# Router and shared expert in single precision, shared weights loaded ahead, context turned before the fourth latent tile

### What is the reference?

```python
def even_mixer(a, ac, w_in, ...):              # a: 512 tokens, ac: 256 context tokens
    u_a, cq, ckv, kr = split_even(a @ w_in)
...
    uc_kv = ac @ w_in[:, IN_A + Q_LORA:]
...
def moe_ffn(h, router_w, router_bias, w_gate, w_up, w_down, sw_gate, sw_up, sw_down):
    scores = jax.nn.sigmoid(h @ router_w)      # 64 experts
    sel = scores + router_bias                 # 4 of 8 groups, then 6 experts for each token
...
    routed = ...                               # blocks of 128 rows of one expert, D_EXPERT = 256
    shared = (jax.nn.silu(h @ sw_gate) * (h @ sw_up)) @ sw_down     # D_SHARED = 256
    return routed + shared
```

### Which lines change?

`fT` holds the turned rows once, in float32: ScalarE copies the first half of each tile from PSUM, VectorE the second. Router and shared expert multiply float32 tiles directly, one product instead of three, and the cutting of their weights and hidden rows goes. The shared weights have a place of their own, `ws`, in the memory of `wl`, and are loaded from the start of the residual on, ahead of the wait for the mixer's last product. The first routed expert's weights no longer wait for the cutting of the shared ones. In layer 0's mixer `rows_turned(1)` stands ahead of the fourth token tile. Counters follow, and two semaphores for swapped weights become one (lines for semaphores are left out below).

```diff
         wh = mm("wh", [P, 3, UNIT], f32r)
+        rf = region()
+        ws = rf.enter_context(nc.sbuf_tensor("ws", [P, 3, UNIT], f32))
+        rf.close()
         wl = mm("wl", [P, 3, UNIT], f32r)
...
         rf = region()
-        fTl = rf.enter_context(nc.sbuf_tensor("fTl", [P, KC, N], f32r))
+        gap_f = rf.enter_context(nc.sbuf_tensor("gap_f", [P, KC, N], f32))
         rf.close()
...
         rf = region()
-        fTh = rf.enter_context(nc.sbuf_tensor("fTh", [P, KC, N], f32r))
+        fT = rf.enter_context(nc.sbuf_tensor("fT", [P, KC, N], f32))
         rf.close()
...
         rw = rf.enter_context(nc.sbuf_tensor("rw", [P, KC, EXPERTS], f32))
-        rwh = rf.enter_context(nc.sbuf_tensor("rwh", [P, KC, EXPERTS], f32r))
-        rwl = rf.enter_context(nc.sbuf_tensor("rwl", [P, KC, EXPERTS], f32r))
         rf.close()
         sg = mm("sg", [P, 2, DE])
+        rf = region()
+        hT = rf.enter_context(nc.sbuf_tensor("hT", [P, 2, 2, P], f32))
+        rf.close()
         hTh = mm("hTh", [P, 2, 2, P], f32r)
...
             def arrived(self, b, i, u):
-                return (16 if u == 2 else 32) * (i + self.off + 1 + (self.l + 1 if b == 0 else 0))
+                return (16 if u == 2 else 32) * (i + self.off + 1)
             def shared_arrived(self, u):
-                return (16 if u == 2 else 32) * (self.off + self.l + 1)
+                return (16 if u == 2 else 32) * (self.l + 1)
             def split(self, b, i, u):
-                return (self.l + 1) + self.n(b, i) + 1 if u == 2 else 2 * (self.l + 1) + 2 * self.n(b, i) + u + 1
-            def shared_split(self, u):
-                return self.l + 2 * self.off + 1 if u == 2 else 2 * self.l + 4 * self.off + u + 1
+                return self.n(b, i) + 1 if u == 2 else 2 * self.n(b, i) + u + 1
+            def expert_block(self, b, i):
+                return self.n(b, i) + 1
...
-                def half(r, name, j, u, src):
-                    sp.dma_start(raw(r)[:, j * (UNIT // 2):(j + 1) * (UNIT // 2)].rearrange("p (k n) -> p k n", n=DE),
-                                 src.rearrange("(p k) n -> p k n", k=KC)[:, u * KC // 2:(u + 1) * KC // 2, :]).then_inc(s[f"w_in{r}"], 16)
-                sp.wait_ge(y_ps, 2 * TT * (l + 1))
+                def half(name, j, u, src):
+                    sp.dma_start(ws[:, u, j * (UNIT // 2):(j + 1) * (UNIT // 2)].rearrange("p (k n) -> p k n", n=DE),
+                                 src.rearrange("(p k) n -> p k n", k=KC)[:, u * KC // 2:(u + 1) * KC // 2, :]).then_inc(s[f"sh_in{u}"], 16)
...
                     for j, name in enumerate(("sh_w_gate", "sh_w_up")):
-                        half(u, name, j, u, a[name][l])
-                sp.dma_start(raw(2), a["sh_w_down"][l].rearrange("(p j) n -> p (j n)", j=2)).then_inc(s["w_in2"], 16)
+                        half(name, j, u, a[name][l])
+                sp.dma_start(ws[:, 2, :], a["sh_w_down"][l].rearrange("(p j) n -> p (j n)", j=2)).then_inc(s["sh_in2"], 16)
+                sp.wait_ge(y_ps, 2 * TT * (l + 1))
                 for t in range(TT):
...
                         sp.wait_ge(s["w_d" if u == 2 else "w_gu"], cn.split(b, i - 1, u))
-                    elif b == 0:
-                        sp.wait_ge(s["w_d" if u == 2 else "w_gu"], cn.shared_split(u))
-                    elif u:
+                    elif b and u:
                         sp.wait_ge(s["gu"], cn.tile(TT - 1))
...
             for t in range(TT + TC):
+                if t == TT - 1:
+                    rows_turned(1)
                 if t == TT:
-                    rows_turned(1)
                     pe.wait_ge(t_out, 3 * KC)
...
                 if t >= 2:
-                    pe.wait_ge(s["fT_out"], at(l, "fT_out", 2 * (t - 1)))
+                    pe.wait_ge(s["fT_act"], at(l, "fT_act", t - 1))
+                    pe.wait_ge(s["fT_dve"], at(l, "fT_dve", t - 1))
                 for g in range(2):
...
                 if half == 0:
-                    pe.wait_ge(s["rw_lo"], at(l, "rw_lo", 1))
-                pe.wait_ge(s["fT_out"], at(l, "fT_out", 4 * (half + 1)))
+                    pe.wait_ge(s["rconst_in"], at(l, "rconst_in", 32))
+                pe.wait_ge(s["fT_act"], at(l, "fT_act", 2 * (half + 1)))
+                pe.wait_ge(s["fT_dve"], at(l, "fT_dve", 2 * (half + 1)))
                 for k in range(KC):
-                    ins = split_mm(bank(6)[0:EXPERTS, cols], rwh[:, k, :], rwl[:, k, :], fTh[:, k, cols], fTl[:, k, cols], k == 0, k == KC - 1)
+                    ins = mmul(bank(6)[0:EXPERTS, cols], rw[:, k, :], fT[:, k, cols], start=(k == 0), stop=(k == KC - 1))
                 ins.then_inc(s["lg_ps"], 1)
...
-                def down(b, n, split, behind=True):
-                    pe.wait_ge(s["ho"], n)
+                def down(b, n, i, split):
+                    pe.wait_ge(s["ho"], cn.expert_block(b, i))
                     pe.wait_ge(s["w_d"], split)
-                    if behind:
-                        pe.wait_ge(s["ye0"], n - 1)
-                        pe.wait_ge(s["ye1"], n - 1)
+                    pe.wait_ge(s["ye0"], n - 1)
+                    pe.wait_ge(s["ye1"], n - 1)
                     for half in range(2):
...
-                tile_gu = lambda t: gate_up(t % 2, lambda k: (fTh[:, k, t * P:(t + 1) * P], fTl[:, k, t * P:(t + 1) * P]), cn.shared_split)
+                def tile_gu(t):
+                    for u in range(2):
+                        pe.wait_ge(s[f"sh_in{u}"], cn.shared_arrived(u))
+                        cols = ws[:, u, :].rearrange("p (j k n) -> p j k n", j=2, n=DE)
+                        for k in range(KC // 2):
+                            ins = mmul(bank(2 + t % 2), fT[:, u * KC // 2 + k, t * P:(t + 1) * P], cols[:, :, k, :], start=(u + k == 0), stop=(u == 1 and k == KC // 2 - 1))
+                        ins.then_inc(s["gu" if u else "gu_h"], 1)
                 def tile_down(t):
-                    down(t % 2, cn.tile(t), cn.shared_split(2), behind=l > 0 or t > 0)
+                    pe.wait_ge(s["h_hi"], cn.tile(t))
+                    pe.wait_ge(s["sh_in2"], cn.shared_arrived(2))
+                    if l > 0 or t > 0:
+                        pe.wait_ge(s["ye0"], cn.tile(t) - 1)
+                        pe.wait_ge(s["ye1"], cn.tile(t) - 1)
+                    for half in range(2):
+                        for j in range(2):
+                            ins = mmul(bank(6 + half), hT[:, t % 2, j, :], ws[:, 2, j * D + half * HB:j * D + (half + 1) * HB], start=(j == 0), stop=(j == 1))
+                        ins.then_inc(s[f"yp{half}"], 1)
...
                     if not first:
-                        down(prior(b, i)[0], cn.block(*prior(b, i)), cn.split(*prior(b, i), 2))
+                        down(prior(b, i)[0], cn.block(*prior(b, i)), prior(b, i)[1], cn.split(*prior(b, i), 2))
...
                 hidden_T(1, cn.block(1, last))
-                down(1, cn.block(1, last), cn.split(1, last, 2))
+                down(1, cn.block(1, last), last, cn.split(1, last, 2))
...
             stats(1)
-            latents(0, TT)
+            latents(0, TT - 1)
             turned(1)
...
-            latents(TT, TT + TC)
+            latents(TT - 1, TT + TC)
             act.wait_ge(lat_out, TT + TC)
...
-                def turned_hi(t):
-                    for g in range(2):
-                        act.wait_ge(s["fT_ps"], at(l, "fT_ps", 2 * t + g + 1))
-                        part = slice(g * KC // 2, (g + 1) * KC // 2)
-                        nc.scalar.activation(fTh[:, part, t * P:(t + 1) * P], pp[l + t % 2][:, g * HB:(g + 1) * HB].rearrange("p (k n) -> p k n", n=P), ACT.Copy).then_inc(s["fT_hi"], 1)
+                def turned_half(t):
+                    act.wait_ge(s["fT_ps"], at(l, "fT_ps", 2 * t + 1))
+                    nc.scalar.activation(fT[:, 0:KC // 2, t * P:(t + 1) * P], pp[l + t % 2][:, 0:HB].rearrange("p (k n) -> p k n", n=P), ACT.Copy).then_inc(s["fT_act"], 1)
...
-                    row = TT + t if l else 2 * TT + t
-                    nc.scalar.activation(yl[:, row // TOPK, row % TOPK, :], h[:, t, :], ACT.Square, accum_out=ssq[:, t:t + 1]).then_inc(sq_done, 1)
+                    nc.scalar.activation(gap_f[:, 2 * t:2 * t + 2, :].rearrange("p a n -> p (a n)"), h[:, t, :], ACT.Square, accum_out=ssq[:, t:t + 1]).then_inc(sq_done, 1)
                     act.wait_ge(s["f_var"], at(l, "f_var", t + 1))
                     nc.scalar.activation(rstd[:, t:t + 1], rstd[:, t:t + 1], ACT.Sqrt).then_inc(s["f_std"], 1)
-                    if t == 0:
-                        act.wait_ge(s["rconst_in"], at(l, "rconst_in", 32))
-                        nc.scalar.activation(rwh[:, :, :], rw[:, :, :], ACT.Copy).then_inc(s["rw_hi"], 1)
-                    else:
-                        turned_hi(t - 1)
-                turned_hi(TT - 1)
+                    if t:
+                        turned_half(t - 1)
+                turned_half(TT - 1)
                 cn = Counts(act, l)
...
```

(58 more changed lines are left out.)

### What did one profiled run look like?

The page is one execution under the profiler, slowest core; times in us unless marked ns, Lnnn a source line. Parts: engine busy times, 40 slices in busy tenths (PEclk is TensorE's granted clock), DMA queues, the critical chain, the costliest instruction groups (busy, mean ns, idle before and its releaser), DMA issues.

```text
span 2105.3 us, 31936 instructions
## 1 busy us (share of the span) xinstructions
PE 1962.4 (93%) x9002; PEld 1477.8 (70%) x9002; DVE 1607.0 (76%) x2203; ACT 1301.7 (62%) x1947; POOL 439.7 (21%) x593
## 2 busy tenths in 40 slices
PE   5899998979999999999996999988999999999985
PEld 3544453567888888888872787476888888888872
DVE  1166664668999999999986433486999999999986
ACT  2214442317888888888871321125888888888871
POOL 2000001002333333333320000001333333333320
PEclk9999999989999999999998899989999999999998
DMA  9244563339999999999979230036999999999957
GB/s 338 89 181 151 209 230 107 110 109 326 376 382 390 382 377 365 378 378 363 381 294 333 72 104 16 26 145 238 369 369 371 388 398 389 384 383 377 375 208 282
DMA packets 185955, 586.53 MB, mean 279 GB/s; under 512 B 41166, under 2 KB 75006, under 8 KB 160689
## 3 DMA queue, kind: packets, MB, share of 16 engines
q1 hardware_dynamic: 145664, 529.52, 67.6%
q0 software_dynamic: 40240, 56.36, 7.4%
HBM read 597.18 MB, written 74.53 MB: 319 GB/s over the span
## 4 chain that ended last, share of the span: by engine, by line
PE 87%; DVE 7%; DMA 3%; ACT 2%; issue 1%; SPq 0%; DVEq 0%; POOLq 0%; ACTq 0%
PE pp L651 20%; PE pp L653 20%; PE pp L652 20%; PE pp L975 5%; PE pp L872 5%; PE pp L726 3%; PE pp L663 2%; PE pp L779 2%; PE pp L1002 2%; PE pp L919 1%; DMA adax<-in_ada_w 1%; PE pp L710 1%; DMA yl<-rows_of_experts 1%; PE pp L818 1%; PE pp L807 1%
## 5 line engine op out<-in xcount | busy, mean ns | idle before, releaser
L1517 DVE TENSOR_TENSOR wl<-adaw,wh 128x1024 fp32r<-128x1024 f32 x532 | 627.6, 1220 | 48.9 <-ACT wh L1184 48.3
L1184 ACT ACTIVATE wh<-adaw 128x1024 fp32r<-128x1024 f32 x532 | 541.0, 1086 | 21.0 <-PE pp L653 18.9
L651 PE MATMUL pp<-wh,xTh 128*128 128x512 f32 x1040 | 419.9, 404 | 11.9 <-DVE xTl L1638 11.9
L652 PE MATMUL pp<-wl,xTh 128*128 128x512 f32 x1040 | 408.9, 393 | 0.0
L653 PE MATMUL pp<-wh,xTl 128*128 128x512 f32 x1040 | 408.4, 393 | 0.0
L1517 DVE TENSOR_TENSOR wl<-raw,wh 128x1024 fp32r<-128x1024 f32 x260 | 307.0, 1222 | 39.1 <-ACT wh L1184 38.8
L620 POOL DMA_INDIRECT rows_of_experts<-yo,yid x130 | 133.8, 1030 | 718.3 <-ACT yo L1232 707.1
L1184 ACT ACTIVATE wh<-raw 128x1024 fp32r<-128x1024 f32 x260 | 263.7, 1082 | 0.0
L651 PE MATMUL pp<-wh,hTh 128*128 128x512 f32 x552 | 229.1, 415 | 13.5 <-DVE hTl L1526 10.0
L651 PEld LDWEIGHTS pp<-wh,xTh 128*128 128x128 f32 x1040 | 198.6, 191 | 50.1 <-DVE xTl L1638 6.2
L653 PEld LDWEIGHTS pp<-wh,xTl 128*128 128x128 f32 x1040 | 196.9, 189 | 42.2
(11 more groups left out here) (298 smaller groups left out, 2679.9 us busy)
## 6 DMA issues: line engine op xcount, KB each, us to landing
adaw<-in_exp_w_gate SPq DMA_DIRECT2D x195, 512.0 KB, 5.4
adaw<-in_exp_w_up SPq DMA_DIRECT2D x195, 512.0 KB, 6.9
adaw<-in_exp_w_down SPq DMA_DIRECT2D x65, 1024.0 KB, 7.6
raw<-in_exp_w_down SPq DMA_DIRECT2D x65, 1024.0 KB, 7.6
adaw<-in_ada_w SPq DMA_DIRECT2D x22, 2048.0 KB, 7.4
raw<-in_exp_w_gate SPq DMA_DIRECT2D x65, 512.0 KB, 4.9
raw<-in_exp_w_up SPq DMA_DIRECT2D x65, 512.0 KB, 6.8
yl<-rows_of_experts SPq DMA_DIRECT2D x16, 1536.0 KB, 9.9
```

Source lines behind the costliest of these rows:

```text
L651: mmul(o, lh, rh, start=start, stop=False)
L652: mmul(o, lh, rl, start=False, stop=False)
L1184: nc.scalar.activation(wh[:, u, cols], raw(r)[:, cols], ACT.Copy).then_inc(s["whd" if u == 2 else "whg"], 1)
L1517: ins = V.tensor_tensor(wl[:, u, cols], raw(r)[:, cols], wh[:, u, cols].bitcast(f32), ALU.subtract)
```

### How long did it take before?

| | |
|---|---|
| time, median of 3 | 2115.57 us (2112.93 to 2119.83) |
| profiled execution | 2107.18 us, span 2105.3 us |
| TensorE matmul busy | 1962.4 us, 93% |
| VectorE busy | 1607.0 us, 76% |
| ScalarE busy | 1301.7 us, 62% |
| chain that ended last | TensorE 87%, VectorE 7%, DMA 3%, ScalarE 2% |
| granted TensorE clock, mean | 0.964 |

### Did it help?

Change in run time: -0.32%.

| | before | after |
|---|---|---|
| time, median of 8 | 2113.27 us (2109.86 to 2119.83) | 2106.02 us (2103.89 to 2111.95) |
| ratio, 95% interval | | 0.9968 (0.9952 to 0.9983) |
| span of the profiled execution | 2105.3 us | 2108.3 us |
| TensorE matmul busy | 1962.4 us | 1980.6 us |
| VectorE busy | 1607.0 us | 1584.2 us |

The change gives 7 us instead of 27. VectorE and ScalarE lost 23 and 16 us of work, but TensorE, from which most of the gain was to come, is busy 18 us longer. The two profiled executions alone would even say 3 us slower; the profile of before is the shortest execution of it that was seen.

What follows compares the result with a forecast made beforehand. The prediction took a serial chain of waits, short of overlap, as the bound. 10.6 us a layer, 21 for two, 1 more in the first and 4 from turning made 26 to 28 us: 2088 us, range 2078 to 2099.

Steps and rivals of the forecast that it cites:

- the price of a single precision product: Router and shared expert on TensorE: one single precision product of 512 columns costs 0.43 us, a high-and-low one 0.23.
- The shared expert: From one-hot products to last eviction: 72 split products, 16.6 us, become 24 single ones, 10.3 us; 6.3 us a layer go.
- VectorE's cut of the shared down weights: Between mixing and experts: VectorE's split of these weights stands in the chain with 2.27 us a layer and goes.
- The router: After the mixing: 5.0 us of products become 3.4; with one copy less 2 us a layer, 1 more in the first.
- The turned context: Early stage: turning before the fourth latent tile covers TensorE's 4.05 us wait on ScalarE; about 4 us go and last.
- The way to slower: Router through first expert block: TensorE stays at half clock, 36 products cost 0.43 us, 7 us a layer more, 2123; slower 0.02.

### Why was the prediction wrong?

**The main cause.** The kernel became 7 us faster instead of 27: single precision in router and shared expert, from which some 22 us were expected, gave nothing (alone it took 2113.3 us against 2112.4), and what was gained came from turning the context sooner. The step that failed is the price of a single precision product. The prediction put one of 512 columns at 0.43 us, from a chain entry of 13.75 us with "x32", as if 32 were products. They are instructions, and a single precision product is two of them: the code has 16 products there, and for the 64 gate-and-up products of the changed kernel its trace has 128 instructions. The price is 0.86 us. Three products of high and low parts cost 3 x 0.23 = 0.69. So the change makes each shared product dearer by 0.17 us instead of cheaper by 0.26. Shown directly: with every second term of the shared sums left out in layer 1, so that there was one instruction of 0.43 us for each product of the full sum, the stretch from the mixer's end to the routed experts fell from 81.1 to 68.1 us in that layer and the kernel took 2094.4 us, 18.0 less than the kernel before, where the whole change took 7.3 less. The Trainium skill, in "FP8 and Floating Point Precision", section "TensorE Precision Notes", says that true FP32 takes 4 passes through the array. The traces agree: two instructions, each 0.43 us against 0.23 us for a product of rounded parts, make 0.86 us, 3.7 times its time.

**The shared expert, predicted 6.3 us a layer.** This is the step in which the wrong price weighs most: 24 products were taken for 10.3 us, and their 48 instructions make 20.6 where the split products made 16.6. The last eviction of the shared tiles in the second layer, in the first trace of the kernel before and in the kernel after:

```profile
1434.82 0.69 DVE L1533 COPY acc<-pp 128x512 f32<-128x512 f32 x1 [3.16 <-PE pp L653]
1436.81 0.69 DVE L1537 COPY acc<-pp 128x512 f32<-128x512 f32 x1 [3.85 <-PE pp L955]
```

From the end of the one-hot products to it before has 1413.75 to 1434.82, 21.1 us; after has 1411.18 to 1436.81, 25.6. So 4.5 us more instead of 6.3 less. The first layer went from 20.8 to 25.8, 5.0 more. Together that is 22 us away from the forecast, the largest part of what was missing. From the last eviction to the first routed product it stayed 6.7 us.

**VectorE's cut of the shared down weights, predicted 2.3 us a layer.** It left the chain, and TensorE took its place there. The two first shared tiles are now 32 instructions of 0.44 us, 14.0 us, and VectorE waits for the second; then the third tile, 6.9 us, stands ahead of the small product that the tables need. From the sigmoid to the one-hot products it was 25.0 us in both layers of the first trace of the kernel before and is 24.7 and 25.0 after. With half of the shared products left out it was 22.5: the term was real, and was hidden behind the mis-priced products.

**The router, predicted 2 us a layer and 1 more in the first.** The forecast took its 8 single precision products for 3.4 us at the lower clock, with the same wrong price. They are 16 instructions and took 5.1 us, at a granted clock of 0.71; the 24 instructions before took 5.4 us at 0.51. From the mixer's end to the sigmoid it is 13.0 to 13.2 us in every trace of the single precision kernel, against 14.0 to 15.3 in the three traces in which the weights are still cut (two of the kernel before, one of it with the turning alone); in the first two traces 14.7 became 13.0 in the first layer and 14.0 became 13.0 in the second. What shortened it is that nothing is cut between turning and product, and that ScalarE no longer stands at the weights' arrival. Loading them sooner had no part in that: with the loads put back behind the mixer's last product, the change took 2106.8 us and the sigmoid came 13.1 us behind the mixer's end.

**The turned context, predicted 4 us.** Right in its mechanism, too small in its size. Alone it took the kernel from 2112.4 to 2106.7 us, ratio 0.9971 (0.9958 to 0.9984): the whole gain of the change. These times, 3.4 to 8.9 us by the interval, do not exclude the 4 us; the traces do. From the eviction of the third tile to the last product of the context it is 18.8 to 19.1 us in three traces with the old order and 12.2 in four with the new, 6.5 to 6.8 less, and from there to the mixer's end 321.8 to 322.4 us in all seven. The 4.05 us in which TensorE stood behind ScalarE's scaling are most of it. Besides, the context products became faster. They came behind the idle time at a granted clock of 0.68, in part at the lower level, and took 5.48 us; now they come behind the fourth tile at 1.00, and tile and context take 8.73 us together, where they had taken 5.16 (from one eviction of a tile to the next) + 5.48. Windows over the turning and the context's products, first before (length, busy us of PE, PEld, DVE, ACT, POOL, granted clock, DMA share, GB/s):

```profile
62.40:70.50 8.10, 2.73 (x16) 1.97 (x15) 0.00 (x0) 7.06 (x17) 1.90 (x1) 0.80 0.01 4
70.50:76.00 5.50, 5.46 (x33) 5.46 (x34) 0.00 (x0) 0.28 (x1) 0.00 (x0) 0.68 0.00 0
```

and after, over fourth tile and context:

```profile
62.00:67.00 5.00, 5.00 (x17) 2.88 (x17) 0.00 (x0) 4.45 (x10) 1.90 (x1) 1.00 0.03 10
67.00:70.70 3.70, 3.70 (x34) 3.70 (x33) 0.00 (x0) 0.77 (x2) 0.00 (x0) 1.00 0.00 0
```

The granted clock is the third number from the end. The Trainium skill, "TensorE: Matmul & The Clock Gate", section "What's actually happening", describes the array's clock as throttled by default and released by activity. The rows agree: 0.68 behind a wait, 1.00 without one.

**What made up for the dearer products.** Router and shared expert in single precision, without the turning, took 2113.3 us against 2112.4, ratio 1.0004 (0.9993 to 1.0016). By the first trace of either kernel this part would have cost 6.6 us: from the mixer's end to the first product of the routed experts it was 78.0 and 77.5 us in the two layers, and is 81.0 and 81.1. But the stretch of before is not one length: six readings in three traces are 77.5, 78.0, 78.4, 80.6, 80.6 and 80.8 us. In the three long ones the one-hot products come 26.2 to 26.9 us behind the sigmoid, in the three short ones 25.0. In the 13 us from the sigmoid on, which hold the first shared tiles, the granted clock is 0.87 in the long and 1.00 in the short ones. What goes with it is how long TensorE stood idle between the router's last product and the first shared one: 2.0, 2.1 and 2.3 us in the long ones, 1.0, 1.4 and 1.7 in the short ones. No run changed this wait alone, so that it is the reason is not shown. After the change it is 0.7 to 0.9 us, the clock 1.00, and all readings that the halved products leave untouched lie between 80.9 and 81.3. So the change exchanged a stretch that was some 3 us shorter in three of six readings for a steady one near the longer of its lengths. The mean of the six, 79.3, would still leave 1.7 us a layer against the change; the times, with an interval from 1.5 us faster to 3.4 us slower for both layers, find nothing. How often before is in which length, the timed executions do not say.

**The way to slower** that was named, a first routed block wholly at half clock, did not come: the first block's products take 0.43 us each in its first 5 us, before and after alike, and 0.23 behind them. Nor do the forecast's own terms give its 2123 us: without the shared expert's 12.6 us, 13.6 us of gain are left, and 36 products at 0.20 us more in two layers cost 14.4, so it comes to about 2116.

### What carries over to other kernels?

Count the instructions of a row against the products in the code before taking a price from it: here "x32" stood for 16 products, and that factor of two turned a gain into nothing. Here three products of rounded high and low parts (0.69 us for 512 columns) were cheaper than one in single precision (0.86 us), so the latter pays only where the cutting, not TensorE, is on the chain. When a step leaves one engine's part of a chain, work out what the next engine needs at the same place, and take two traces before stage lengths are set against each other at a level of some microseconds.

### What did the runs show of the hardware?

A stretch of 80 us in one unchanged kernel differed by 3 us from one execution to the next, with a granted clock of 1.00 or 0.87 over the same products. And taking a 4 us wait out ahead of TensorE shortened the stage by 6.5 to 6.8 us in the traces, 1.9 of them since the products behind it no longer ran in part at the lower clock; the kernel's time fell by 5.7 us (ratio 0.9971, 0.9958 to 0.9984).
